# Dropping the landing rule in front of the expert-row gathers of a hybrid encoder block

## The chip, the cores and the metric

The kernel runs on all 8 cores of one Trainium2 chip. Each core computes 64 of the 512 tokens by itself; no core sends anything to another. The metric is the time on the device in microseconds, taken from the slowest core, lower is better.

## The reference, cut to what matters

One encoder block: a token mixer (a Mamba-2 part and a sparse attention part), then PEER, a retrieval of single-neuron experts. The change is in PEER. Each token has 8 heads, each of which picks 16 of 16384 experts; an expert is a row of `u` and a row of `v`, both 1024 wide, float32.

```python
def peer_ffn(h, w_q, subkeys, u, v):
    ...
    s1 = jnp.einsum("thd,hnd->thn", q[..., :half], sk[:, 0])
    s2 = jnp.einsum("thd,hnd->thn", q[..., half:], sk[:, 1])
    v1, i1 = lax.top_k(s1, PEER_TOPK)
    v2, i2 = lax.top_k(s2, PEER_TOPK)
    ...
    g = jax.nn.softmax(sc, axis=-1).astype(h.dtype)
    ...
        act = jax.nn.gelu(jnp.einsum("thkd,td->thk", u[ee], hh), approximate=False)
        return jnp.einsum("thk,thkd->td", gg * act, v[ee])
```

## The kernel before

**Up to PEER.** SyncE streams weights of 512 KB each through a ring of 8 buffers, TensorE multiplies, and the other engines prepare operands and read results out. This part ends at about 351 us in the profile. GpSimd's program is in order: its share of the weights' preparation first, then the gathers.

**The rows of the experts.** A core has 64 tokens and 8 heads. The two halves of the heads lie on the two halves of the 128 partitions, so partition p of a tile belongs to one token and one of two heads. The picks are numbered by *slot*: 4 pairs of heads x 16 picks = 64 slots (SLOTS). A slot needs, on each of the 128 partitions, one expert's row of `u` and one of `v`. `u` and `v` lie side by side in HBM as one table UV, 2048 numbers (8 KB) a row. One gather (an indirect DMA that GpSimd issues) fetches one slot: 128 rows, 1.05 MB. The last 8 slots (56 to 63, from APART on) are fetched in two halves, U and V apart, 0.52 MB each.

**The order of the gathers** is the list GATHERS, 72 entries, numbered n from 0: n = 0 to 47 are whole rows of slots 0 to 47, 48 to 55 the U halves of slots 56 to 63, 56 to 63 the whole rows of slots 48 to 55, and 64 to 71 the V halves of slots 56 to 63. Gather n goes into buffer n % NB; NB is 15. Each buffer has its own semaphore `row_in` for the landing.

**What follows a landing.** VectorE forms the dot product of the U half with the token's vector (`products`, L1297, an operation it writes as CUSTOM_DVE_ANT_0), in batches of 4 slots. ScalarE then applies GELU to the four results (L783), VectorE multiplies in the softmax weights (L1309), ScalarE writes a placing matrix for each slot (`place`, L790), and TensorE multiplies the V half by it and sums in `bank[2]` (L1793, four matmul records a slot). With that the buffer is used: TensorE raises `row_used`, in order of slots. For the 8 slots whose halves are apart, the U buffer is used when VectorE has its dot product (`dot_done`). The placing of slots 56 to 63 comes last of all, behind slot 55. At the end VectorE scales and adds (L1323, L1324) and the result goes out.

**Where the indices come from.** VectorE picks them in sets of 8 slots (`idx_ready`): sets 1 to 4 ahead of the first dot product, sets 5 and 6 after the batch of slots 12 to 15, sets 7 and 8 after that of slots 28 to 31.

**What a gather waits for** on GpSimd, in this order: its index set, where it is the first of one; the landing of an earlier gather, by AHEAD (7 in front for the first 48 gathers, 5 in front for the others); for n = 11 the end of the query products, as buffers 11 to 14 lie in the ring of the weights; and from n = 15 on the last use of the buffer.

Of the kernel before, what the change touches and what calls it, by code (L numbers as in the profile page):

```python
# [64 lines left out]
WHOLE = APART - 8  # L65
GATHERS = [("UV", s) for s in range(WHOLE)] + [("U", s) for s in range(APART, SLOTS)]
# [4 lines left out]
DOT_ORDER = {s: i for i, s in enumerate(sorted(U_AT, key=U_AT.get))}  # L71
FOUR = 4
BATCHES = [s // FOUR for s in DOT_ORDER if s % FOUR == 0]
AHEAD = [7 if n < WHOLE else 5 for n in range(len(GATHERS))]

FIRST_ROUNDS = 6

# [68 lines left out]
def build(nc, A):  # L146
# [122 lines left out]
    NB, OVER_RING = len(row_kb), len(row_kb) - RING // 2  # L269
# [3 lines left out]
    with ctx:  # L273
        bank = [ctx.enter_context(nc.psum_tensor(f"bank{i}", [P, 512], F)) for i in range(8)]

        def sem(name):
            return ctx.enter_context(nc.semaphore(name))
# [4 lines left out]
        row_in = [sem(f"row_in{i}") for i in range(NB)]  # L282
# [47 lines left out]
        def unit(u):  # L330
            if u in KV_UNITS:
                return kvw[:, u[1]]
            return side[SIDE.index(u)][:] if u in SIDE else ring[:, UNIT_AT[u] % RING]

        def wait_unit(eng, u):

            if u in SIDE:
                eng.wait_ge(side_in, 16 * len(SIDE))
                return
            if u in KV_UNITS:  # L340

                eng.wait_ge(x_in[u[1]], 32)
                return
            i = UNIT_AT[u]
            eng.wait_ge(unit_in[i % RING], 16 * (i // RING + 1))
# [77 lines left out]
        @block.gpsimd  # L423
        def _(pool):
            step = Steps(pool, pool_step)
            for t, v in ((eps, EPS), (ident, 0.0), (ones, 1.0), (tri, 1.0), (after, 1.0), (fold, 0.0)):
                step(pool.memset(t[:], v))
            step(pool.iota(iota16[:], [[1, PK]], base=0, channel_multiplier=0, allow_small_or_imprecise_dtypes=True))
            step.wait()

            step(pool.affine_select(out=ident[:], in_=ident[:], compare_op=ALU.not_equal, fill=1.0, base=0,
                                    pattern=[[-1, P]], channel_multiplier=1))
            step(pool.affine_select(out=tri[:], in_=tri[:], compare_op=ALU.is_ge, fill=0.0, base=0,
                                    pattern=[[1, P]], channel_multiplier=-1))
            step(pool.affine_select(out=after[:], in_=after[:], compare_op=ALU.is_gt, fill=0.0, base=0,
                                    pattern=[[-1, P]], channel_multiplier=1))

            for off in (0, 64, -64):
                step.wait()
                step(pool.affine_select(out=fold[:], in_=fold[:], compare_op=ALU.not_equal, fill=1.0, base=off,  # L440
                                        pattern=[[-1, P]], channel_multiplier=1))
            step.wait()
            pool.sem_inc(consts_made, 1)


            def low_part(u):

                m = SPLIT[u]
                pool.wait_ge(w_hi, m + 1)
                pool.tensor_tensor(wlo[m % 2][:], unit(u), whi[:, m % 2].bitcast(F), ALU.subtract).then_inc(w_lo, 1)  # L450

            for u in UNITS:
                if u in SPLIT:
                    low_part(u)
                elif u in ROW_ORDER:
                    row, k = u[1] // NK, u[1] % NK
                    if k == 0:
                        wait_unit(pool, u)  # L460

                        if row >= 2:
                            pool.wait_ge(row_mm, row - 1)
                        elif row:
                            pool.wait_ge(tp_done, 9)
                            pool.wait_ge(cb_done, 1)
                        else:
                            pool.wait_ge(mod_mm, NK // 2 + 1)
                        pool.tensor_scalar(ada[row % 2][:], unit(u), cT[:, 0:1], 0.0, ALU.mult, ALU.add).then_inc(row_added, 1)
                    else:  # L470
                        pool.wait_ge(row_scaled, ROW_ORDER[u] - row)
                        pool.wait_ge(row_added, ROW_ORDER[u])
                        pool.tensor_tensor(ada[row % 2][:], ada[row % 2][:], unit(u), ALU.add).then_inc(row_added, 1)  # L473


            for n, (table, s) in enumerate(GATHERS):
                if table != "V" and s % 8 == 0:

                    pool.wait_ge(idx_ready, s // 8 + 1)
                far = AHEAD[n]  # L480
                if n >= far:

                    pool.wait_ge(row_in[(n - far) % NB], 16 * ((n - far) // NB + 1))
                if n == OVER_RING:

                    pool.wait_ge(pq_done, QH)
                if n >= NB:
                    freed, old = GATHERS[n - NB]
                    if freed == "U":
                        pool.wait_ge(dot_done, DOT_ORDER[old] + 1)  # L490
                    else:
                        pool.wait_ge(row_used, old + 1)
                if table == "UV":
                    pool.indirect_dma_start(out=rows[n % NB][:].rearrange("p h d -> p (h d)"), out_offset=None, in_=A["UV"],  # L494
                                            in_offset=bass.IndirectOffsetOnAxis(ap=idx[:, s:s + 1], axis=0)
                                            ).then_inc(row_in[n % NB], 16)
                else:

                    h = "UV".index(table)
                    pool.indirect_dma_start(out=rows[n % NB][:, h], out_offset=None, in_=A["UV"].rearrange("n (h d) -> (n h) d", h=2),  # L500
                                            in_offset=bass.IndirectOffsetOnAxis(ap=idx2[:, h, s - APART:s - APART + 1], axis=0)
                                            ).then_inc(row_in[n % NB], 16)
# [1390 lines left out]
```

## Time and profile before

| | |
|---|---|
| three runs, us | 577.48, 578.20, 565.02 (median 577.48) |
| the profiled execution, us | 565.31 |
| its slowest core's span (core 7), us | 563.6 |
| spans of the cores, us | 551.6 to 563.6 |
| busy share of the span: TensorE, VectorE, ScalarE, GpSimd | 72%, 56%, 39%, 40% |
| gathered by GpSimd's queue | 10368 packets, 67.11 MB |
| loaded by SyncE's queue | 24912 packets, 89.76 MB |

The span is the time from the first to the last instruction of the slowest core. Times in rows of the trace count from the start of that span. Granted clock (PEclk) is the share of TensorE's full clock that the chip allowed. "DMA share" is the mean busy share of the core's 16 DMA engines in a stretch.

### The profile page before, as it was taken

To read this page: it belongs to the slowest core of one execution; us is meant where nothing else is said; L and a number is where in the kernel's file an instruction comes from. 1 tells how busy PE (TensorE), PEld (TensorE's weight loads), DVE (VectorE), ACT (ScalarE), POOL (GpSimd) and SP (SyncE) were. 2 spreads that over 40 slices of the span, in tenths; PEclk is the share of its full clock that TensorE was granted. 3 is DMA by queue.
4 is the path that set the end of the run, shared out by engine and by line. 5 is a ranking of instruction groups with operands and counts; after the bars stand their busy time and mean duration, and the time that the engine had idled before them with its cause. 6 is when DMAs were issued, how large, how long until landed. Compare 5 with 4: busy or idle time off the path is not lost.

```text
span 563.6 us, 6382 instructions; the slowest of 8 cores (551.6 to 563.6 us)
## 1 busy us (share of the span) xinstructions
PE 406.2 (72%) x2220; PEld 230.0 (41%) x2220; DVE 317.1 (56%) x780; ACT 217.3 (39%) x377; POOL 226.5 (40%) x141
## 2 busy tenths in 40 slices
PE   0779998999979999999999999233445542334057
PEld 0437874567636566566574556111111110011012
DVE  2566565789877563464353235964495378447430
ACT  3345353584724697779724213220121012001010
POOL 1000111152965578568700000545634453348651
PEclk9998999999989999999999999768667676977569
DMA  7999629783598958759887996899999999999994
GB/s 200 332 326 332 183 83 297 219 295 144 161 324 261 305 199 315 232 190 293 261 287 247 332 321 237 258 338 336 337 343 335 336 331 341 336 331 319 335 338 174
DMA packets 35312, 157.29 MB, mean 279 GB/s; under 512 B 4048, under 2 KB 4176, under 8 KB 27984
## 3 DMA queue, kind: packets, MB, share of 16 engines
q1 hardware_dynamic: 24912, 89.76, 49.3%
q0 software_dynamic: 10368, 67.11, 35.3%
q8 instruction: 18, 0.29, 0.2%
q14 instruction: 14, 0.11, 0.1%
HBM read 156.60 MB, written 0.26 MB: 278 GB/s over the span
## 4 chain that ended last, share of the span: by engine, by line
PE 42%; DMA 32%; DVE 9%; issue 6%; ACT 5%; POOL 5%; SPq 0%; DVEq 0%; POOLq 0%; ACTq 0%
DMA row<-UV,idx 24%; PE bank L1464 12%; PE bank L1353 7%; PE bank L1793 4%; PE bank L1408 3%; DMA ring<-units 3%; POOL row L494 3%; PE bank L1562 3%; DMA kvw<-kv 3%; DMA xT<-xT 2%; POOL ada L473 2%; PE bank L1687 1%; PE bank L1447 1%; PE bank L1550 1%; ACT ring L658 1%
## 5 line engine op out<-in xcount | busy, mean ns | idle before, releaser
L1793 PE MATMUL bank<-row,place 128*64 128x512 f32 x256 | 83.3, 813 | 119.1 <-ACT place L790 119.1
L494 POOL DMA_INDIRECT row<-UV,idx x56 | 79.3, 1416 | 145.7 <-DVE idx L1257 71.2
L1297 DVE CUSTOM_DVE_ANT_0 row<-row,h 128x1024 f32<-128x1024 f32 x64 | 77.5, 1224 | 72.2 <-DMA row<-UV,idx 71.9
L450 POOL TENSOR_TENSOR wlo<-ring,whi 128x1024 fp32r<-128x1024 f32 x20 | 47.4, 2370 | 132.2 <-ACT whi L529 132.2
L1793 PEld LDWEIGHTS bank<-row,place 128*64 128x64 f32 x256 | 23.0, 187 | 178.8 <-ACT place L790 139.6
L473 POOL TENSOR_TENSOR ada<-ada,ring 128x1024 f32<-128x1024 f32 x28 | 67.8, 2422 | 23.8 <-ACT ring L658 21.3
L975 DVE SCALAR_TENSOR_TENSOR cacc<-bank,pack,cacc 128x511 f32<-128x511 f32 (+2 forms) x60 | 44.9, 749 | 38.7 <-ACT cacc L596 36.7
L1464 PE MATMUL bank<-hTh,whi 128*128 128x512 f32 x160 | 64.6, 404 | 0.0
L1464 PE MATMUL bank<-hTh,wlo 128*128 128x512 f32 x160 | 62.5, 390 | 0.0
L1464 PE MATMUL bank<-hTl,whi 128*128 128x512 f32 x160 | 62.5, 390 | 0.0
L783 ACT ACTIVATE gel<-dots 128x4 f32<-128x4 f32 x16 | 3.3, 206 | 135.5 <-DVE dots L1297 135.5
L1353 PE MATMUL bank<-ring,h_last 128*64 128x512 f32 (+1 forms) x192 | 43.0, 576 | 4.1 <-DMA ring<-units 4.1
L1464 PEld LDWEIGHTS bank<-hTh,whi 128*128 128x128 f32 x160 | 30.0, 188 | 19.3 <-issue 13.6
L500 POOL DMA_INDIRECT row<-UV,idx x16 | 24.9, 1555 | 21.9 <-DMA row<-UV,idx 11.4
L1464 PEld LDWEIGHTS bank<-hTh,wlo 128*128 128x128 f32 x160 | 30.0, 188 | 6.6
L1464 PEld LDWEIGHTS bank<-hTl,whi 128*128 128x128 f32 x160 | 30.1, 188 | 5.7
L658 ACT ACTIVATE ring<-ring,cT 128x1024 f32<-128x1024 f32 x28 | 30.5, 1139 | 2.3 <-DMA ring<-units 2.3
L529 ACT ACTIVATE whi<-ring 128x1024 fp32r<-128x1024 f32 x20 | 21.0, 1051 | 19.0 <-DMA ring<-units 19.0
L1105 DVE TENSOR_TENSOR xdec<-bank,wS 128x128 f32<-128x128 f32 x64 | 14.0, 281 | 19.7 <-PE bank L1575 16.2
L596 ACT ACTIVATE cacc<-bank,pack 128x512 f32<-128x512 f32 x20 | 15.5, 773 | 17.8 <-PE bank L1464 17.7
L1353 PEld LDWEIGHTS bank<-ring,h_last 128*64 128x64 f32 x192 | 12.6, 138 | 21.3 <-issue 14.1
L790 ACT ACTIVATE place<-fold,coef 128x64 f32<-128x64 f32 x64 | 17.2, 337 | 6.6 <-DVE coef L1309 4.1
(345 smaller groups left out, 636.0 us busy)
## 6 DMA issues: line engine op xcount, KB each, us to landing
ring<-units SPq DMA_DIRECT2D x149, 512.0 KB, 7.1
side<-side SPq DMA_DIRECT2D x7, 512.0 KB, 7.9
xT<-xT SPq DMA_DIRECT2D x4, 512.0 KB, 9.6
kvw<-kv SPq DMA_DIRECT2D x4, 512.0 KB, 15.2
row<-UV,idx POOLq DMA_INDIRECT x72, 21.1
rows<-rows SPq DMA_DIRECT2D x1, 1024.0 KB, 9.9
gssd<-g_ssd SPq DMA_DIRECT2D x1, 512.0 KB, 5.8
rows<-rows SPq DMA_DIRECT2D x1, 512.0 KB, 7.1
```

What stands on the lines that cost most here:

```text
L450: pool.tensor_tensor(wlo[m % 2][:], unit(u), whi[:, m % 2].bitcast(F), ALU.subtract).then_inc(w_lo, 1)
L473: pool.tensor_tensor(ada[row % 2][:], ada[row % 2][:], unit(u), ALU.add).then_inc(row_added, 1)
L494: pool.indirect_dma_start(out=rows[n % NB][:].rearrange("p h d -> p (h d)"), out_offset=None, in_=A["UV"], in_offset=bass.IndirectOffsetOn ...
L500: pool.indirect_dma_start(out=rows[n % NB][:, h], out_offset=None, in_=A["UV"].rearrange("n (h d) -> (n h) d", h=2), in_offset=bass.Indire ...
L529: act.activation(whi[:, m % 2], unit(u), ACT.Copy).then_inc(w_hi, 1)
L658: act.activation(unit(("row", j)), unit(("row", j)), ACT.Copy, scale=cT[:, j % NK:j % NK + 1]).then_inc(row_scaled, 1)
L790: act.activation(place[:, s % 8], fold[:, 0:OWN], ACT.Copy, scale=coef[:, s:s + 1]).then_inc(placed, 1)
L975: ins = dve.scalar_tensor_tensor(cacc[:, n % 2, k:], bank[n % 2][:, 0:T - k], convw[:, m, 3 - k:4 - k], cacc[:, n % 2, k:], ALU.mult, ALU.add)
L1297: dve.tensor_tensor_reduce(out=r, in0=r, in1=h2[:], scale=1.0, scalar=0.0, op0=ALU.mult, op1=ALU.add, accum_out=dots[:, s:s + 1]).then_inc ...
L1353: ins = pe.matmul(lo_hi(b, h)[:, 0:width], lhs(k), w[:, a, h], start=(k == 0), stop=(k == n * units - 1))
L1464: ins = pe.matmul(bank[n % 2][:], w[:, k], a[:, k], start=(k == 0 and i == 0), stop=(k == NK - 1 and i == 2))
L1793: ins = pe.matmul(lo_hi(bank[2], h), place[:, s % 8], rows[n % NB][:, 1, CW * h:CW * h + CW], start=(s == 0), stop=(s == SLOTS - 1))
```

## The change

Gone are the list AHEAD and the wait that used it. A gather then waits for its index set, for the end of the query products (n = 11), and from n = 15 on for the last use of its buffer.

```diff
 FOUR = 4
 BATCHES = [s // FOUR for s in DOT_ORDER if s % FOUR == 0]
-AHEAD = [7 if n < WHOLE else 5 for n in range(len(GATHERS))]
...
                 if table != "V" and s % 8 == 0:

                     pool.wait_ge(idx_ready, s // 8 + 1)
-                far = AHEAD[n]
-                if n >= far:
-
-                    pool.wait_ge(row_in[(n - far) % NB], 16 * ((n - far) // NB + 1))
                 if n == OVER_RING:

                     pool.wait_ge(pq_done, QH)
```

The instructions and their order stay on every engine; only what they wait for changes. GpSimd's program around gathers 6 to 11 reads as follows before, a row for each gather, with the buffer it writes (row_173 to row_187 are the 15 buffers) and the semaphores it waits for:

```order
L494 DMA row_179<-UV,idx 128x2048
L494 DMA row_180<-UV,idx 128x2048 [waits row_in0]
L494 DMA row_181<-UV,idx 128x2048 [waits row_in1,idx_ready]
L494 DMA row_182<-UV,idx 128x2048 [waits row_in2]
L494 DMA row_183<-UV,idx 128x2048 [waits row_in3]
L494 DMA row_184<-UV,idx 128x2048 [waits pq_done,row_in4]
```

and after:

```order
L489 DMA row_179<-UV,idx 128x2048
L489 DMA row_180<-UV,idx 128x2048
L489 DMA row_181<-UV,idx 128x2048 [waits idx_ready]
L489 DMA row_182<-UV,idx 128x2048
L489 DMA row_183<-UV,idx 128x2048
L489 DMA row_184<-UV,idx 128x2048 [waits pq_done]
```

The `row_in` waits are gone; `idx_ready` and `pq_done` are left. Further back, from gather 15 on, where `row_used` is waited for as well, before:

```order
L494 DMA row_173<-UV,idx 128x2048 [waits row_used,row_in8]
L494 DMA row_174<-UV,idx 128x2048 [waits row_used,row_in9,idx_ready]
L494 DMA row_175<-UV,idx 128x2048 [waits row_used,row_in10]
L494 DMA row_176<-UV,idx 128x2048 [waits row_used,row_in11]
L494 DMA row_177<-UV,idx 128x2048 [waits row_used,row_in12]
```

and after:

```order
L489 DMA row_173<-UV,idx 128x2048 [waits row_used]
L489 DMA row_174<-UV,idx 128x2048 [waits row_used,idx_ready]
L489 DMA row_175<-UV,idx 128x2048 [waits row_used]
L489 DMA row_176<-UV,idx 128x2048 [waits row_used]
L489 DMA row_177<-UV,idx 128x2048 [waits row_used]
```

Here `row_used` is what each of them is left with, and the index set where one begins.

## Rows read from the trace of the kernel before

**Rows 1.** The page, its part 2: the span in 40 equal slices, DMA share and GB/s.
```profile
DMA  7999629783598958759887996899999999999994
GB/s 200 332 326 332 183 83 297 219 295 144 161 324 261 305 199 315 232 190 293 261 287 247 332 321 237 258 338 336 337 343 335 336 331 341 336 331 319 335 338 174
```

**Rows 2.** GpSimd's whole-row gathers (L494): duration, idle time ahead, issue to landing.
```profile
L494 POOL DMA_INDIRECT row<-UV,idx x56: 933/1572/1803, 351.0 to 530.7; - x56
...
  DMA row<-UV,idx: 59.7, 39
  PE bank L1793: 11.9, 5
...
DMA to landing us min/median/max: 7.4/21.4/22.7
```

**Rows 3.** The page, its part 4: the chain that ended last, by line.
```profile
DMA row<-UV,idx 24%; PE bank L1464 12%; PE bank L1353 7%; PE bank L1793 4%; PE bank L1408 3%; DMA ring<-units 3%; POOL row L494 3%; PE bank L1562 3%; DMA kvw<-kv 3%; DMA xT<-xT 2%; POOL ada L473 2%; PE bank L1687 1%; PE bank L1447 1%; PE bank L1550 1%; ACT ring L658 1%
```

**Rows 4.** Busy time by stretch, core 7; last three columns PEclk, DMA share, GB/s.
```profile
360.00:364.00 4.00, 0.00 (x0) 0.00 (x0) 3.73 (x20) 0.00 (x0) 1.61 (x2) 0.50 1.00 283
382.00:502.00 120.00, 54.34 (x160) 14.74 (x160) 68.00 (x183) 18.63 (x58) 55.74 (x37) 0.72 0.99 336
512.00:528.00 16.00, 2.60 (x10) 0.52 (x6) 9.93 (x17) 0.41 (x2) 10.94 (x9) 0.71 1.00 313
528.00:545.00 17.00, 6.16 (x16) 1.62 (x16) 6.58 (x13) 1.27 (x5) 10.01 (x6) 0.60 0.99 335
548.00:555.00 7.00, 7.00 (x28) 2.10 (x26) 0.00 (x0) 2.68 (x10) 2.81 (x3) 0.81 1.00 383
555.00:556.00 1.00, 1.00 (x6) 0.28 (x4) 0.00 (x0) 0.00 (x0) 0.00 (x0) 1.00 0.30 119
556.00:557.00 1.00, 1.00 (x8) 0.39 (x6) 0.00 (x0) 0.00 (x0) 0.00 (x0) 1.00 0.09 25
557.00:558.00 1.00, 1.00 (x8) 0.31 (x6) 0.00 (x0) 0.00 (x0) 0.00 (x0) 1.00 0.00 0
```

**Rows 5.** VectorE in order of time: start, duration, operation, [idle before, releaser].
```profile
381.41 1.23 DVE L1297 CUSTOM_DVE_ANT_0 row<-row,h 128x1024 f32<-128x1024 f32 x1 [1.64 <-DMA row<-UV,idx]
...
457.98 0.22 DVE L1309 SCALAR_TENSOR_TENSOR coef<-gel,gsm,gex 128x4 f32<-128x4 f32 x1 [0.27 <-ACT gel L783]
...
469.28 1.22 DVE L1297 CUSTOM_DVE_ANT_0 row<-row,h 128x1024 f32<-128x1024 f32 x1
...
545.50 1.23 DVE L1297 CUSTOM_DVE_ANT_0 row<-row,h 128x1024 f32<-128x1024 f32 x1 [1.77 <-DMA row<-UV,idx]
...
559.68 0.69 DVE L1323 TENSOR_TENSOR outh<-bank,rows 128x512 f32<-128x512 f32 x1 [12.45 <-PE bank L1793]
560.41 0.69 DVE L1324 TENSOR_TENSOR outh<-outh,x 128x512 f32<-128x512 f32 x1
```

**Rows 6.** TensorE in order of time, the first and the last stretch of L1793.
```profile
373.40 5.18 PE L1793 MATMUL bank<-row,place 128*64 128x512 f32 x16 [16.17 <-ACT place L790]
...
547.67 11.96 PE L1793 MATMUL bank<-row,place 128*64 128x512 f32 x48 [6.22 <-ACT place L790]
```

**Rows 7.** GpSimd in order of time: gathers 0, 7, 14, 15 and 71.
```profile
351.04 1.13 POOL L494 DMA_INDIRECT row<-UV,idx  x1 [71.15 <-DVE idx L1257]
...
359.69 0.94 POOL L494 DMA_INDIRECT row<-UV,idx  x1 [0.27 <-issue]
...
381.64 1.80 POOL L494 DMA_INDIRECT row<-UV,idx  x1 [1.08 <-DMA row<-UV,idx]
384.48 1.80 POOL L494 DMA_INDIRECT row<-UV,idx  x1 [1.03 <-DMA row<-UV,idx]
...
550.79 0.94 POOL L500 DMA_INDIRECT row<-UV,idx  x1 [0.32 <-DMA row<-UV,idx]
```

**Rows 8.** Busy time by stretch as in rows 4, but of core 6.
```profile
548.00:552.00 4.00, 3.72 (x18) 0.90 (x14) 0.24 (x1) 0.00 (x0) 0.00 (x0) 1.00 0.05 22
```

## The prediction

> **What bounds the kernel now.** I read the page first, then the waits of GpSimd, then its gathers one by one, then the DMA share by stretch. The page's slices [rows 1] split the span in two. Up to slice 25 the DMA engines are busy on and off. From slice 26 to the last but one they are at 9 tenths or more and move 313 to 343 GB/s by stretch. That last third is the gather stage: 72 gathers, 67.11 MB, issued between 351.0 and 550.8 us.
>
> By the waits alone this stage seems to be held by the rule that is given up. GpSimd idles 59.7 us ahead of whole-row gathers on "DMA row" and 11.9 us on "PE bank" [rows 2]; the half-row gathers add smaller sums of the same kind. The chain of waits gives 24% of the span to "DMA row<-UV,idx", and it runs through the issue of gathers, 3% for that line [rows 3]. A gather takes 21.4 us in the median from issue to landing [rows 2].
>
> The DMA share tells it another way. Between 382 and 502 us the 16 DMA engines are busy 0.99 of the time, and they stay at 0.99 to 1.00 up to 555 us [rows 4]. So the 21.4 us are not a latency that more gathers in flight would hide: they are seven transfers standing in one queue. One transfer follows from two landings. The dot product of slot 7 starts as its row lands, at 381.41, and that of the 64th gather (slot 55) at 545.50 [rows 5]. Between them land gathers 8 to 63 (counted from 0): 40 whole, 8 halves, 8 whole, which is 52 whole ones of 1.049 MB in 164.09 us. That is **3.16 us for each**, or 332 GB/s. Seven of them are 22.1 us, close to the 21.4 that was read. An empty queue lands a gather in as little as 7.4 us [rows 2], so seven in flight could have carried one each 7.4/7 = 1.1 us if latency were the limit. It isn't; the transfers are.
>
> The end hangs on the landing of slot 55. Its dot product starts at 545.50; TensorE gets its first placing matrix of that batch and begins at 547.67, works 11.96 us through the last 12 slots, and VectorE's two last operations start at 559.68 and 560.41 [rows 5, 6]. The eight V halves behind it (4.2 MB) have landed by about 556 to 557 us: the rate falls from 383 to 119 to 25 GB/s and then to nothing [rows 4]. They are some 2 us ahead of TensorE's last slot, so TensorE, released by slot 55, ends last.
>
> **The change part by part.** The list AHEAD and one wait per gather go: 65 waits on a landing (gathers 7 to 71). No instruction is added, none changes its place on any queue, and bytes, buffers and the order of the gathers stay. What is left is the index wait, the one on pq_done, and the wait for the buffer's last use.
>
> *What is released.* Gathers 0 to 7 start 1.2 us apart already, up to 359.69 [rows 7]: nothing is gained there. Gathers 8 to 14 need no used buffer and would follow at once; 8 needs the second index set. Gather 14 is issued at 381.64 now and would be at about 368 to 370. From 15 on, gather n waits until TensorE has used the V half of the one 15 in front. Slot 0 is used about 374.7 (373.40 plus a quarter of the 5.18 us that four slots take) [rows 6], against 384.48 for gather 15 now [rows 7]: 10 us earlier. In steady work slots are used in fours: the last row of a batch lands, some 2.2 us later TensorE starts (545.50 to 547.67), and each slot takes about 1.3 us. Gather 4b+15 is thus issued 3.5 us after landing 4b+3 and lands 12 transfers after it: 12 x 3.16 - 3.5 = 34.4 us, and the fourth of that batch about 40 us. So **the time from issue to landing should rise from 21.4 to some 34 to 40 us**, and nothing arrives sooner. This is the whole of the change: waiting moves from GpSimd into the DMA queue.
>
> *Does the queue ever run dry without the rule?* Its deepest gap is where VectorE picks indices between two batches, 457.98 to 469.28 us, 11.3 us without a dot product [rows 5]. Slot 4b is then used about 20 us after landing 4b-1: 1.5 for the last dot, 11.3, four dots of 1.2, 1 to TensorE, 1.3 for its first slot. In that time 6.3 transfers pass. Gathers up to 4b+14 are issued, up to 4b+5 landed, so about 9 are in flight, 28 us of work. Cost: 0. If that cover were gone, each microsecond without a transfer would be a microsecond at the end.
>
> *GpSimd's issue.* Gathers take GpSimd 0.93 to 1.80 us each [rows 2]; they are not on the path as long as one takes less than 3.16 us. Issuing in fours changes nothing of that. VectorE's dots take 1.23 us next to it as before. Cost: 0.
>
> *The half rows.* Between 512 and 528 us the rate is 313 GB/s against 336 before and 335 after it [rows 4], with the share at 1.00. If five gathers in front (half of them small) were too short a queue, the change gives it back: 16 x (1 - 313/336) = 1.1 us. The share of 1.00 says no engine was idle, so I take 0 and keep -1.1 as an end. The upper end, for issue in fours, is in the rivals.
>
> *The tail.* The last gather is issued about 537 instead of 550.79 us [rows 7], and has 2 us to spare already. Gain: 0, and 0 behind slot 55 too.
>
> Sum: 0, with -1.1 to about +2 (half a transfer either way on the last landings). The profiled execution took 565.31 us with a span of 563.6. **Forecast 565.0 us.** Three runs are shown, 565.02, 577.48 and 578.20; the profiled one stands by the fastest. The median of 577.48 is 2.2% above it, and the changed kernel may show times as far apart.
>
> The Trainium skill ("DMA: Bandwidth & Descriptors", section "Queues, rings and completion order") says that each DMA engine takes descriptors of a ring in the ring's order. The landings here agree: they come in issue order, about three microseconds apart. By that rule a gather queued sooner behind the same work lands no sooner, the same 0.
>
> **The rivals.** *Same, as above:* 565 us, 561 to 568. Chance 0.85.
>
> *Slower, because gathers that are issued close together are moved more slowly.* The trace has two such places. Gathers 0 to 7 go out 1.2 us apart [rows 7], and at 360 to 364 us, when they are moved, the rate is 283 GB/s at a share of 1.00. Another run of quick issues lies at 507 to 520 us, where the rate is 313 [rows 4]. Without the rule all gathers go out in fours with up to 14 queued. If the whole stage ran at 313 instead of 336, it would take 164 x (336/313 - 1) = 12.1 us more: 577 us; at 283 it would be 31 us more. It decides once the stage's rate falls under some 315 GB/s (11.3 us). Against it: seven stay queued after 368 us too, and the rate is 336 [rows 4]; at the first place the cores are just entering the stage, at the second the packets are half as large. Chance 0.09.
>
> *Slower through one lagging engine.* The skill's same page (section "Latency and other measured facts") calls DMA engines 7 and 15 usually slower under GpSimd's descriptors. As a mechanism here: a gather has landed when the slowest engine has its share; the rule keeps the others at most seven transfers (22 us) in front of it, and without it they could take bandwidth from it for up to 14. That would show at the end as a long thin tail. Here the rate falls from 383 to 25 GB/s within 2 us [rows 4], so the lag is about 2 us of the 22 that the rule allows; the rule isn't what holds them together. With 11.3 us more of lag or over, 577 us. Chance 0.02.
>
> *Faster, because the chain of waits is right.* If the time between a landing and the next issue were on the path, the whole share of that GpSimd line, 3% of 563.6 = 17 us, could go: 548 us. Against it stands a share of 0.99 all through [rows 4]. Chance 0.02.
>
> *Faster through a higher rate.* The engines can move more: 383 GB/s at 548 to 555 us, when the last stage of core 6 was over, which moved 22 GB/s at 548 to 552 [rows 4, 8]. If a deeper queue brought that with all cores at work, 164 x (1 - 332/383) = 22 us would go: 543 us. With seven queued the rate is 336, from 528 us on with five it is 335 [rows 4], so depth doesn't seem to buy rate, and I give it 0.02. By the skill ("HBM Reference", "Specifications (TRN2)") two cores share a stack and get some 358 GB/s each; an estimate by that page is 164 x (1 - 332/358) = 12 us at best, 553 us.
>
> **How the numbers follow.** A measurement of this kernel can tell about 2% (11 us) from no change. Faster by more: 0.04 (the last two rivals). Slower by more: 0.09, most of the two slower rivals; the rest of their 0.11 ends short of 2%. Within 2%: 0.87. The time is that of the likeliest case, 565. The range is 560 to 579: its own 561 to 568, below it part of a small gain in rate, above it the slower rivals at 577 and the 578.2 that the kernel before shows in one of its runs.
>
> **What the changed profile would show.** Right: GpSimd's waits on "DMA row" ahead of gathers gone, waits on TensorE (L1793's matmuls) and, for the last V halves, VectorE in their place; median issue to landing 34 to 40 us; gather 15 issued near 375; DMA share still 0.98 to 1.00 and 330 to 338 GB/s between 382 and 545 us; slot 55's dot product at 545.5 within 2 us. Wrong: a rate that moves by over 2% in that stretch either way (issue in fours costs or pays), stretches of a share under 0.9 (the queue ran dry), or a last V half that lands after TensorE asks for it.

## The result, and the profile after

| | before | after |
|---|---|---|
| median of 20 runs each, us | 563.21 | 566.01 |
| profiled execution's slowest core (core 7), span, us | 563.6 | 562.0 |
| ratio after / before, 95% interval | | 1.0048 (1.0031 to 1.0064) |

The changed kernel is slower by 0.48%, 2.7 us. That is within the 2% that I called no change, and within the range, but clear of noise at 20 runs, and I had forecast a change of 0. Some executions of either kernel, two of the first three of before (577.48 and 578.20) among them, are disturbed and some per cent longer, and the ratio compares undisturbed ones alone.

The stretch up to the gathers differs from one execution to the next (they begin at 351.0 us in the profile before, at 347.5 in the one after), so spans hide the effect. From the first gather to the end core 7 took 212.5 us before (351.04 to 563.58) and 214.6 after (347.48 to 562.04). In the mean over the eight cores it is 211.9 and 212.4, so these two profiles alone don't give the size of the loss; the 20 runs do.

The page's part 2 of the kernel after, DMA share and GB/s in 40 slices, answers to [rows 1]. The gather stage looks as it did, except for the last slice, 84 GB/s where it was 174:

```profile
DMA  8999729774798778668798995999999999999992
GB/s 218 331 341 320 238 73 283 240 229 149 214 328 264 246 283 294 203 218 271 263 321 239 331 323 182 307 343 341 338 336 343 332 336 349 334 328 331 341 350 84
```

GpSimd's gathers after, whole rows (L489) and halves (L495), answer to [rows 2]: what its idle time ahead ended with, and issue to landing. The waits on "DMA row" are gone, waits on TensorE stand in their place. The median to landing went from 21.4 to 33.1 us for whole rows, and is 29.8 for halves:

```profile
L489 POOL DMA_INDIRECT row<-UV,idx x56: 932/937/1960, 347.5 to 512.9; - x56
...
  PE bank L1788: 70.1, 21
...
DMA to landing us min/median/max: 18.9/33.1/37.1
```
```profile
L495 POOL DMA_INDIRECT row<-UV,idx x16: 932/937/1902, 475.5 to 535.1; - x16
...
  PE bank L1788: 23.2, 5
...
DMA to landing us min/median/max: 28.1/29.8/30.1
```

The chain of waits by line, of the page after, answers to [rows 3]. "DMA row" fell from 24% to 20%, and the gather line of GpSimd (3%) has left the listed lines; the time did not follow:

```profile
DMA row<-UV,idx 20%; PE bank L1459 11%; PE bank L1348 7%; DMA ring<-units 4%; PE bank L1788 4%; DVE row L1292 3%; PE bank L1403 3%; DMA kvw<-kv 3%; PE bank L1557 3%; POOL ada L472 2%; DMA xT<-xT 2%; PE bank L1682 1%; PE bank L1722 1%; PE bank L1545 1%
```

Busy time by stretch of the kernel after, core 7, columns as in [rows 4] (the stretch and its length, busy us and instructions of TensorE, its weight loads, VectorE, ScalarE and GpSimd, then granted clock, DMA share and GB/s):

```profile
382.00:502.00 120.00, 50.61 (x154) 13.49 (x150) 67.75 (x182) 17.35 (x53) 48.08 (x41) 0.73 0.99 338
512.00:528.00 16.00, 0.00 (x0) 0.00 (x0) 7.88 (x14) 0.20 (x1) 8.80 (x9) 0.63 1.00 328
528.00:545.00 17.00, 5.61 (x18) 1.62 (x20) 7.71 (x14) 1.97 (x8) 0.93 (x1) 0.70 0.99 344
545.00:548.00 3.00, 3.00 (x8) 0.91 (x10) 0.00 (x0) 1.87 (x8) 0.00 (x0) 0.50 0.99 403
548.00:549.00 1.00, 1.00 (x4) 0.24 (x2) 0.00 (x0) 0.35 (x1) 0.00 (x0) 0.50 0.80 328
549.00:550.00 1.00, 1.00 (x4) 0.24 (x2) 0.00 (x0) 0.00 (x0) 0.00 (x0) 0.50 0.58 229
550.00:551.00 1.00, 1.00 (x6) 0.38 (x4) 0.00 (x0) 0.35 (x1) 0.00 (x0) 0.85 0.49 188
551.00:552.00 1.00, 1.00 (x8) 0.37 (x6) 0.00 (x0) 0.35 (x1) 0.00 (x0) 1.00 0.27 111
552.00:553.00 1.00, 1.00 (x8) 0.34 (x6) 0.00 (x0) 0.00 (x0) 0.00 (x0) 1.00 0.11 45
```

Two things are to be seen. The queue never runs dry and the rate of the long stretch is the same (338 GB/s against 336). But the end has changed shape: before, the rate fell from 383 to 25 GB/s within 2 us [rows 4]; now it falls over five, 328, 229, 188, 111, 45. Some of the 16 DMA engines are done while others still have work. That is the thin tail that the prediction named for its rival of a lagging engine.

The trace shows it directly. Each gather raises its semaphore by 16, in 16 single steps, as many as the core has DMA engines. I read each step as one engine being through with its share; the trace holds the 16 moments, without the engine's name. I call the time from the first to the last of the 16 the *spread*. Means over the 8 cores, by gather (those with 16 recorded moments), read from one profiled execution of each kernel of this study (e1 to e12 are the experiments of the next section):

```
gather             8   24   40   48   50   52   54   55   56   60   63   66   71
before           1.4  1.8  2.1  2.1  2.7  2.8  2.1  2.2  2.1  2.0  1.9  2.6  2.2
after            1.6  1.7  1.8  2.0  2.6  3.7  4.8  5.4  5.6  5.8  5.7  6.0  5.8
e1_late_rule     1.3  1.6  2.0  2.2  2.7  2.5  1.6  1.8  2.0  1.8  1.9  2.7  2.6
e2_early_rule    1.4  1.7  2.0  2.1  3.0  4.1  5.0  5.5  6.2  6.4  6.5  6.4  6.2
e3_u_rule        1.4  1.7  2.0  2.2  2.7  3.3  2.2  2.2  2.1  2.2  2.2  2.8  3.4
e4_tail_rule     1.9  1.8  1.8  2.0  2.8  4.0  4.7  4.2  2.2  2.3  2.2  2.4  2.3
e5_whole_free    1.6  1.7  1.6  1.8  1.8  1.7  1.7  1.8  1.7  1.9  1.7
e6_whole_rule    1.8  1.9  1.9  1.9  1.9  1.8  2.1  2.0  1.9  1.8  1.7
e7_tables_free   1.7  2.1  2.3  2.4  3.0  3.3  3.9  3.9  4.2  4.2  4.3  4.9  4.5
e8_tables_rule   1.6  1.7  1.9  2.0  2.4  2.3  1.8  1.9  1.8  1.6  1.7  2.6  1.9
e9_v_rule        1.4  1.8  1.8  2.1  2.6  3.9  5.1  5.7  5.9  6.3  5.9  4.3  1.5
e10_one_wait     1.6  1.8  2.1  2.4  2.9  3.6  4.1  4.0  1.8  2.3  2.1  2.8  4.0
e11_nine         1.5  1.9  1.9  2.4  2.7  4.1  5.2  6.0  6.3  6.3  6.2  6.1  6.1
e12_three        1.6  1.9  2.0  1.4  1.2  1.4  1.2  1.4  1.7  1.3  1.0  1.3  1.5
```

After the change the engines stay together through the 48 whole rows, drift apart while the eight U halves (48 to 55) are moved, and stay apart. Gather 63, slot 55, on which the end hangs, has landed when its slowest engine has. Its last moment lies 1.1 us behind the mean of its 16 before, and 3.3 us after (means over the cores).

### The profile page after: what moved, and what is told of

Read it like the earlier page. It is cut to its first block, busy times and chain, and to the rows that moved or that the text cites. A ratio compares the mean times of both kernels' runs of the same rounds, so it can differ in the third digit from the quotient of the medians.

```text
span 562.0 us, 6329 instructions; the slowest of 8 cores (551.7 to 562.0 us)
## 1 busy us (share of the span) xinstructions
PE 403.8 (72%) x2220; PEld 228.7 (41%) x2220; DVE 315.9 (56%) x780; ACT 217.1 (39%) x377; POOL 201.5 (36%) x141
## 4 chain that ended last, share of the span: by engine, by line
PE 40%; DMA 29%; DVE 16%; ACT 7%; issue 2%; another core or an unknown queue 2%; POOL 2%; SPq 0%; DVEq 0%; ACTq 0%; POOLq 0%
DMA row<-UV,idx 20%; PE bank L1459 11%; PE bank L1348 7%; DMA ring<-units 4%; PE bank L1788 4%; DVE row L1292 3%; PE bank L1403 3%; DMA kvw<-kv 3%; PE bank L1557 3%; POOL ada L472 2%; DMA xT<-xT 2%; PE bank L1682 1%; PE bank L1722 1%; PE bank L1545 1%
## 5 line engine op out<-in xcount | busy, mean ns | idle before, releaser
L489 POOL DMA_INDIRECT row<-UV,idx x56 | 62.6, 1118 | 154.1 <-DVE idx L1252 71.4
L495 POOL DMA_INDIRECT row<-UV,idx x16 | 16.8, 1050 | 26.1 <-PE bank L1788 23.2
L591 ACT ACTIVATE cacc<-bank,pack 128x512 f32<-128x512 f32 x20 | 15.4, 772 | 17.6 <-PE bank L1459 17.4
L1348 PEld LDWEIGHTS bank<-ring,h_last 128*64 128x64 f32 x192 | 12.6, 138 | 21.0 <-issue 14.1
```

The lines of the kernel that those rows point to most:

```text
L1348: ins = pe.matmul(lo_hi(b, h)[:, 0:width], lhs(k), w[:, a, h], start=(k == 0), stop=(k == n * units - 1))
```

## The experiments

All kernels compute the whole block. "Ratio" is against the kernel before, on the same chip, with its 95% interval; the edits are shown against the kernel before too. The first four split the rule by stage. The theory (A in the texts below): the loss is made where rows are fetched in halves. The rival B: gathers issued close together move more slowly, which was the prediction's own likelier case of a slowdown. A rival C, in the texts of e1 and e2, has the loss spread evenly.

**e1: the rule for gathers 48 to 71 alone.**

```diff
-AHEAD = [7 if n < WHOLE else 5 for n in range(len(GATHERS))]
+AHEAD = [0 if n < WHOLE else 5 for n in range(len(GATHERS))]
...
-                if n >= far:
+                if far and n >= far:
```

> The rule is kept (5 in front) for gathers 48 to 71 alone, and dropped for 0 to 47. Theory A: the cost of the change is made where the rows are fetched in halves. There the 16 DMA engines drift apart when nothing holds them to the slowest: in the traces the 16 landings of a whole-row gather 56 to 63 lie 2.0 us apart on average before (mean over 8 cores) and 5.7 us after, while for gathers 32 to 47 they are 2.1 and 1.8 us apart. So this kernel should be at 0.997 to 1.001 of the time before, with 2 to 3 us of spread for gathers 56 to 63. Rival B (gathers issued in fours, or 8 to 14 at once at the start, move more slowly): the time is lost in the long first stretch, so this kernel stays at 1.003 to 1.006 like the changed one. Rival C (the last stretch is neutral and the loss is spread evenly): 1.002 to 1.004.

Ratio 1.0004 (0.9988 to 1.0020), spread 1.9 us at gather 63. Its slowest core, 6, by stretch, columns as above, keeps near its rate up to the last microsecond of its transfers:

```profile
549.00:550.00 1.00, 1.00 (x6) 0.28 (x4) 0.00 (x0) 0.49 (x2) 0.00 (x0) 1.00 1.12 389
550.00:551.00 1.00, 1.00 (x8) 0.35 (x6) 0.00 (x0) 0.20 (x1) 0.00 (x0) 1.00 0.82 328
551.00:552.00 1.00, 1.00 (x8) 0.35 (x6) 0.00 (x0) 0.00 (x0) 0.00 (x0) 1.00 0.73 299
552.00:553.00 1.00, 1.00 (x6) 0.28 (x4) 0.00 (x0) 0.00 (x0) 0.00 (x0) 1.00 0.16 53
```

The whole first stretch may be free: quick issue and a deep queue of whole rows cost nothing that can be told from 0 (at most 0.2%). B falls; C wanted 1.002 to 1.004 and falls with e2.

**e2: the rule for gathers 0 to 47 alone.** The list reads `[7 if n < WHOLE else 0 ...]`, with the same guard (so too in e3 to e12).

> The rule is kept (7 in front) for gathers 0 to 47 alone, and dropped for 48 to 71, where rows come in halves and the last whole ones follow. Theory A: all of the loss is here: 1.003 to 1.006 of the time before, spread of the 16 landings of gathers 56 to 63 at 5 to 8 us. Rival B (quick issue in the first stretch costs): 0.999 to 1.001. Rival C (even): 1.001 to 1.003.

Ratio 1.0054 (1.0037 to 1.0072), spread 6.5 us at gather 63. All of the loss is here. The tail of its slowest core, core 1, runs on for four slices:

```profile
551.00:552.00 1.00, 1.00 (x6) 0.38 (x4) 0.00 (x0) 0.00 (x0) 0.00 (x0) 0.50 0.76 307
552.00:553.00 1.00, 1.00 (x6) 0.27 (x4) 0.00 (x0) 0.35 (x1) 0.00 (x0) 0.50 0.29 119
553.00:554.00 1.00, 1.00 (x6) 0.28 (x4) 0.00 (x0) 0.35 (x1) 0.00 (x0) 0.97 0.07 29
554.00:555.00 1.00, 1.00 (x6) 0.28 (x4) 0.00 (x0) 0.35 (x1) 0.00 (x0) 1.00 0.06 25
555.00:556.00 1.00, 1.00 (x8) 0.41 (x6) 0.00 (x0) 0.00 (x0) 0.00 (x0) 1.00 0.13 37
```

The two kernels measure the price as well. Counted from the first gather, in the mean over 8 cores, the 16 moments of gather 63 have their mean at 190.5 us in both, so the same bytes have moved as fast; the last of the 16 is at 191.7 in e1 and at 194.5 in e2. That is 2.8 us, 0.50% of 563, and the two ratios differ by 0.50%. It is one profile of each, but the others fall the same way: the last moment of gather 63 is at 191.2 to 192.0 us in e1, e3, e4, e8 and e10, which keep the rule or a wait at the halves or right behind them, and at 193.5 to 194.5 in after, e2, e9 and e11 (e7, whose halves lie elsewhere, is at 192.1).

**e3: for gathers 48 to 55 alone**, `[5 if WHOLE <= n < APART else 0 ...]`.

> The rule (5 in front) holds for gathers 48 to 55 alone, the eight U halves; the whole rows 56 to 63 and the V halves behind are free. Theory A with the drift made while the U halves are moved and the queue behind them is deep: holding 48 to 55 back leaves 56 to 63 free to pile up behind them (they wait only for used buffers, which come free some 10 us later), so most of the drift may still come: spread for 56 to 63 of 3 to 6 us, ratio 1.001 to 1.005. If the U halves' own depth makes it, spread is 2 to 3 us and the ratio 0.998 to 1.001. Rival B: 1.003 to 1.006 with a spread of 2 to 3 us.

Ratio 0.9993 (0.9978 to 1.0009), spread 2.2 us at gather 63: the second of the two readings, the U halves' own depth makes the drift. Eight waits do all that 65 did.

**e4: for gathers 56 to 71 alone**, `[5 if n >= APART else 0 ...]`.

> The rule (5 in front) holds for gathers 56 to 71 alone; the U halves 48 to 55 are free, and are issued some 20 us before they are moved. Theory A with the drift made behind the U halves (a deep queue of gathers 56 and up while the halves move): the rule cuts that queue, spread for 56 to 63 is 2 to 3 us and the ratio 0.998 to 1.001. If the depth of the U halves themselves makes the drift, the spread is 4 us or more at gather 55, and falls again behind it: ratio 1.000 to 1.003. Rival B: 1.003 to 1.006.

Ratio 1.0012 (0.9995 to 1.0029). The spread grows to 4.7 us at gather 54, as in the changed kernel, and is 2.2 at gather 56, where the rule begins. This is the second of its readings too: 4.2 us at gather 55, and a fall behind it. The drift is made by the U halves in a deep queue (e3, e4), but it can be met in either place, by a queue that is short when the halves move (e3) or behind them, before slot 55's row (e4); the interval of e4 doesn't tell 0 from 0.2%.

My reading of how the rule brings the engines together is that the fast ones run out of work until the slow ones are through. A sign of it can be seen: core 4 of e4, where the held gathers begin, in stretches of 2 us:

```profile
508.00:510.00 2.00, 2.00 (x8) 0.47 (x4) 1.64 (x3) 0.00 (x0) 0.00 (x0) 0.62 1.04 385
510.00:512.00 2.00, 0.38 (x2) 0.00 (x0) 1.28 (x4) 0.21 (x1) 1.31 (x1) 1.00 0.84 303
512.00:514.00 2.00, 0.00 (x0) 0.00 (x0) 1.00 (x2) 0.00 (x0) 1.80 (x1) 0.74 0.85 221
```

From 160 to 165 us behind the first gather the mean share over the eight cores is 0.93 to 0.98 in the six kernels with halves that hold gathers back there with five in front (before, e1, e3, e4, e8, e10), and 1.00 to 1.01 in the five that don't, or with nine (after, e2, e7, e9, e11). The share counts a packet's time in the stretch in which it starts and can pass 1. The dips are small: e10's is 0.07 x 5 = 0.4 us of work, while the lag of the slowest engine behind the mean shrinks there from 2.2 us at gather 55 to 1.1 at gather 56. What closes the rest is not shown.

**e5 and e6: no halves at all**, all 64 slots as whole rows in order of slots, e5 without waits on landings, e6 with 7 in front. This leaves 64 gathers of the same bytes.

```diff
-APART = SLOTS - 8
-WHOLE = APART - 8
-GATHERS = [("UV", s) for s in range(WHOLE)] + [("U", s) for s in range(APART, SLOTS)]
-GATHERS += [("UV", s) for s in range(WHOLE, APART)] + [("V", s) for s in range(APART, SLOTS)]
+APART = SLOTS
+WHOLE = APART
+GATHERS = [("UV", s) for s in range(SLOTS)]
...
-AHEAD = [7 if n < WHOLE else 5 for n in range(len(GATHERS))]
+AHEAD = [0 for n in range(len(GATHERS))]   # e6: 7
```

> All 64 slots are fetched as whole rows in order of slots (no U and V halves, 64 gathers, the same bytes), and no gather waits for a landing. TensorE's last slots then follow the last landing: the end comes about 12.5 - 12 + a few us later than before, an estimate of 2 to 6 us for the loss of the halves, in this kernel and in its partner with the rule alike. Theory A (halves make the 16 engines drift apart, and only there the rule is worth something): the spread of the 16 landings stays at 1.5 to 2.5 us up to the last gather, and the time is within 0.2% of the partner's. If a deep queue alone makes the engines drift: spread of 5 us and more at gathers 56 to 63 here, and the partner is 0.4% or more faster.

> The partner: all 64 slots as whole rows, each gather waits for the landing of the seventh in front. Theory A: spread 1.5 to 2.5 us and a time within 0.2% of the kernel without the rule. If depth alone makes the drift: 0.4% or more faster than it.

Ratios 1.0055 (1.0032 to 1.0078) without the rule and 1.0043 (1.0027 to 1.0059) with it: both 2 to 3 us slower than before, the size expected for the loss of the halves at the end, and not told apart from each other. The spread is 1.7 us at gather 63 in both, though the queue is as deep in e5 as in the changed kernel. The gathers by the DMA view, count and median us from issue to landing, of e5:

```profile
row<-UV,idx POOLq DMA_INDIRECT x64, 33.3
```

and of e6:

```profile
row<-UV,idx POOLq DMA_INDIRECT x64, 21.2
```

A deep queue of whole rows drives nothing apart. The drift needs the halves as well as the depth.

**e7 and e8: the halves from tables of their own**, e7 without the rule, e8 with it.

```diff
+        "Uhalf": a["peer_u"][0], "Vhalf": a["peer_v"][0],
...
-                    pool.indirect_dma_start(out=rows[n % NB][:, h], out_offset=None, in_=A["UV"].rearrange("n (h d) -> (n h) d", h=2),
-                                            in_offset=bass.IndirectOffsetOnAxis(ap=idx2[:, h, s - APART:s - APART + 1], axis=0)
+                    pool.indirect_dma_start(out=rows[n % NB][:, h], out_offset=None, in_=A[table + "half"],
+                                            in_offset=bass.IndirectOffsetOnAxis(ap=idx[:, s:s + 1], axis=0)
```

> The changed kernel (no waits on landings), but the halves of slots 56 to 63 are read from two tables of their own, in which rows of 4 KB lie one behind the other, instead of from the first or second 4 KB of every 8 KB of the common table. Packets, bytes and order are the same. D1 (the drift comes from where the halves lie: one side of every 8 KB): spread for gathers 56 to 63 falls to 2 to 3 us and the ratio to 0.998 to 1.001. D2 (it comes from packets half as large): spread 5 to 8 us as in the changed kernel and 1.003 to 1.006.

> The kernel before with its rule, the halves read from two tables of their own. It tells what the tables do by themselves. D1: halves are moved at the same 336 GB/s as whole rows, ratio 0.995 to 0.999 (up to 1.1 us at the U halves, as much at the V halves). D2: no change, 0.999 to 1.001, spread 2 to 3 us.

e7: 1.0000 (0.9979 to 1.0021), spread 4.3 us at gather 63, between the two forecasts. e8: 1.0020 (0.9989 to 1.0050), spread 1.7 us; the tables bring nothing by themselves. So rows of 4 KB make the engines drift even where they lie one behind the other, and part of the drift comes with taking one side of every 8 KB: the kernels that read the common table without the rule have 5.7 to 6.5 us at gather 63. Why either does is open. The interval of e7 lies below that of the changed kernel, so the smaller drift is worth something. But this pair doesn't show a price of the drift that is left: the last moment of gather 63 is 0.8 us later in e7 than in e8 (192.1 and 191.3 us behind the first gather), or 0.14%, and the measured ratios lie the other way, with intervals too wide to tell.

**e9: for gathers 64 to 71 alone**, the V halves, `[5 if n >= WHOLE + 16 else 0 ...]`.

> The rule (5 in front) holds for gathers 64 to 71 alone, the eight V halves at the end. Theory A says that the loss is the lateness of slot 55's row (gather 63), which lands last on the slowest of the 16 DMA engines: the rule comes too late for it. Spread at gathers 56 to 63 stays at 5 to 7 us and the ratio at 1.003 to 1.006; only behind gather 63 does the spread fall. If the loss were at the V halves (they land too late for TensorE), the ratio would be 0.998 to 1.001.

Ratio 1.0035 (1.0013 to 1.0056), as theory A expected; the spread is 5.9 us at gather 63 and 1.5 at gather 71. Bringing the engines together behind slot 55 doesn't help: the loss is the landing of slot 55, not of the V halves.

**e10: one wait**, gather 56 for the landing of gather 51, `[5 if n == APART else 0 ...]`.

> One wait of the rule alone is kept: gather 56 waits for the landing of gather 51. Theory A: that one wait is enough to bring the 16 engines together behind the U halves, since gathers 56 and up are held until the slowest engine is through gather 51. Spread 4 to 5 us at gather 54, 2 to 3 us at 56 to 63; ratio 0.998 to 1.002. If the rule acts gather by gather, the spread comes back to 5 us or more by gather 63, and the ratio is 1.003 to 1.006.

Ratio 0.9998 (0.9977 to 1.0019). The spread is 4.0 us at gather 55, 1.8 at 56 and 2.1 at 63. GpSimd in order of time, core 1, gathers 55 to 57:

```profile
494.90 1.12 POOL L500 DMA_INDIRECT row<-UV,idx  x1 [7.27 <-PE bank L1793]
509.91 1.30 POOL L494 DMA_INDIRECT row<-UV,idx  x1 [13.89 <-DMA row<-UV,idx]
511.48 1.37 POOL L494 DMA_INDIRECT row<-UV,idx  x1 [0.27 <-issue]
```

One wait, which leaves GpSimd idle for 13.89 us with nothing else to do, gives back all that the change lost, within the interval.

**e11 and e12: how deep.** From gather 48 on with 9 and with 3 in front.

> The rule from gather 48 on with 9 in front instead of 5, none before 48. Nine halves are some 14 us of transfer, more than the 5 to 8 us by which the engines drift when free, so theory A expects the rule to bind little while the halves move: spread at 56 to 63 of 4 to 6 us, ratio 1.001 to 1.005. If any pacing by landings were enough (its being there, not its depth), spread 2 to 3 us and 0.998 to 1.001.

> The rule from gather 48 on with 3 in front, none before 48. Three halves are 4.7 us of transfer, and an empty queue needs up to 7.4 us from issue to landing: the queue should run dry while the halves move. Expected: spread at most 2 us, DMA share under 0.9 somewhere between 505 and 525 us and behind 545, ratio 1.002 to 1.010. If the rule costs nothing at any depth: 0.998 to 1.001.

Nine: 1.0037 (1.0012 to 1.0061), spread 6.2 us, a little over the 4 to 6 expected and no better than no rule. Three: 1.0080 (1.0049 to 1.0111), spread 1.0 us at gather 63, the tightest of all, and the slowest kernel. Its core 1 by stretch, DMA share and GB/s at the end of each row:

```profile
500.00:505.00 5.00, 2.41 (x6) 0.77 (x8) 3.83 (x7) 1.27 (x5) 3.79 (x3) 0.50 0.63 179
505.00:510.00 5.00, 2.77 (x12) 0.66 (x8) 2.60 (x5) 0.20 (x1) 3.06 (x3) 0.93 0.78 279
510.00:515.00 5.00, 0.00 (x0) 0.00 (x0) 2.77 (x6) 0.00 (x0) 3.09 (x3) 0.75 0.85 245
```

The queue runs dry among the halves. (The 7.4 us of the text above are the shortest time from issue to landing in the kernel before, not the longest.) Five in front is between the two: few enough to hold the engines together, enough to keep the mean share of the stretch above at 0.93 or more.

No version here is faster than the kernel before; e1, e3 and e10, and e4 as far as its interval tells, equal it with fewer waits.

## Why the prediction was wrong

**Right.** The transfers bound the stage, and no gather landed sooner for having been issued sooner: the queue went from seven to about eleven deep (33.1/3.16 = 10.5), and 382 to 502 us moved 338 GB/s where it had moved 336 [rows 4]. The queue didn't run dry. GpSimd's waits on landings turned into waits on TensorE. Time from issue to landing was forecast to rise to 34 to 40 us and rose to 33.1, just under. VectorE was also named as a releaser for the last V halves, and does not appear (the view of L495 above has TensorE alone). Gather 15 was forecast 23.7 us behind the first. On cores 0 to 3 it is 24.4 to 24.6 behind; GpSimd in order of time of core 3, whose first gather is at 343.5:

```profile
367.90 0.94 POOL L489 DMA_INDIRECT row<-UV,idx  x1 [5.83 <-PE bank L1788]
```

On cores 4 to 7 it is 28.4 to 29.3 behind; these are the cores on which ScalarE stalls as the gathers begin (last section), so this forecast holds for one half of the cores only. Slot 55's dot product was forecast at 545.5 within 2 us and starts at 542.74; counted from the first gather it is 195.3 us after and 194.5 before. The chain of waits misled as I said: its GpSimd share went and nothing was gained. The rival of quick issue was given 0.09; e1 shows its price to be 0 within 0.2%. The rival of a higher rate with depth falls too (338 against 336). Its remark on core 6 isn't shown by [rows 8]: each core's times count from its own start.

**The step that failed** is the one on the lagging engine: "so the lag is about 2 us of the 22 that the rule allows; the rule isn't what holds them together". The rule is what holds them together, at the halves: the spread at gather 63 is 1.9 us with it and 5.7 without. Two things are wrong in the step. The 22 us are seven whole rows; where halves move, the rule is five halves, 5 x 1.58 = 7.9 us. Of these the landing, GpSimd's issue and the way to the engines take a part (an empty queue lands a gather in 7.4 us at the least [rows 2]), so my reading is that an engine some 4 to 5 us in front has nothing left to do; the dips of the share under e4 speak for it. e12 shows the same from the other side: with three halves (4.7 us) the share falls to 0.63. And the lag of 2 us that I read off the tail was a lag under the rule; a view of the kernel that has the rule cannot show what is there without it. The spread rises in the kernel before too, to 2.8 us at gather 52, and falls back: the stage where the rule works could be seen in its trace, had I looked at the 16 moments and not at the mean share. The rival's own size, 11 us or more, was far too large, and the forecast time of 565.0 us lies near the measured 566.01 partly by luck: it was taken from a before of 565.02, and the median of 20 is 563.21.

**The terms.** The change was summed to 0, of which "the tail: 0, and 0 behind slot 55 too" was the missing one. Slot 55's last moment fell from 1.1 to 3.3 us behind the mean of its 16: 2.2 us, 0.39% of 563, against the measured 0.48% (0.31 to 0.64). Counted from the first gather, though, that last moment is at 193.0 us in the profile before and 193.5 after, 0.5 us apart, as the profile before is behind already when the whole rows end (mean moment of gather 47 at 153.6 us, against 152.0 to 152.8 in all other kernels). So the 2.2 us compare the engines within a gather, and e1 against e2, 2.8 us, is the cleaner price. The delay passes on to the end unchanged: from the start of slot 55's dot product to TensorE's end it is 15.0 us before and 14.9 after in the mean over the cores. VectorE in order of time of the kernel after, core 7, answers to [rows 5]:

```profile
542.74 1.22 DVE L1292 CUSTOM_DVE_ANT_0 row<-row,h 128x1024 f32<-128x1024 f32 x1 [1.77 <-DMA row<-UV,idx]
...
558.14 0.69 DVE L1318 TENSOR_TENSOR outh<-bank,rows 128x512 f32<-128x512 f32 x1 [13.67 <-PE bank L1788]
```

and TensorE's last stretch, answering to [rows 6]:

```profile
544.91 13.18 PE L1788 MATMUL bank<-row,place 128*64 128x512 f32 x48 [6.54 <-ACT place L785]
```

On this core TensorE ends 15.4 us behind the start of that dot product, and 14.1 before; its granted clock stayed at 0.50 up to 550 us this time. The means above differ by 0.1 us, so this is core 7's own and no part of the loss.

**The small gain at the half rows** (up to 1.1 us) was rightly taken as 0. Between 512 and 528 us core 7 moved 328 GB/s after the change, 313 before [rows 4], but that is one core of one execution, and the same stretch holds other gathers, as they begin 3.6 us earlier after. The mean of gather 63's 16 moments is at 190.5 us both with the rule at the halves (e1) and without (e2): no rate was gained.

The Trainium skill calls DMA engines 7 and 15 usually slower than the others ("DMA: Bandwidth & Descriptors", "Latency and other measured facts"), and the rival came from there. The rival was right in kind, but no run here shows that it is those two, as the traces don't name the engine. For gather 63 in core 7 after the change the 16 moments run from 535.6 to 542.7 us with five of them past 541 and the others spread over the time before, so in this gather it isn't one or two engines behind fourteen.

## What to carry to other kernels

A consumer waits for the last of a transfer's 16 completions, and a queue that the mean share shows as full can hide engines that have run apart (share 0.99, spread 5.7 us here): look at the first and the last of the 16, and at how steeply the rate falls at the very end. Think of a limit on transfers in flight in microseconds of queued work, and try it on both sides. Here three halves (4.7 us) ran dry, five (7.9 us) held the engines together, and nine (14.2 us) didn't. One wait, placed behind the transfers that cause the drift and before the one that something waits for, did as much here as a rule for every transfer. And what is read off a kernel that has a rule is read under that rule: the lag of 2 us was no measure of the lag without it.

## What the runs showed of the hardware that I had not expected

- Gathers of 4 KB rows let the 16 DMA engines drift from 2.0 us apart (gather 48) to 5.6 (gather 56) within eight gathers of 0.52 MB when the queue was deep, while 64 gathers of 8 KB rows at the same depth kept them at 1.7 us (e5). From tables in which the 4 KB rows lie one behind the other the drift was 4.3 us (e7).
- Once apart, the engines with a full queue did not come together by themselves: 5.6 us at gather 56, 5.8 at gather 71. One wait took 4.0 us to 1.8 (e10).
- In all 14 profiles of this study, with the rule and without, ScalarE waits once for 8 to 13 us just as the gathers begin, on the four cores of one die (0 to 3 before, 4 to 7 after), for nothing that the trace shows. It doesn't go by the rule: e1 to e4, run on one chip, have it on cores 4 to 7, and e5 to e12, on two other chips, on cores 0 to 3. The waits between 335 and 375 us of core 7 after, who waited for what, us in total, times, longest:

```profile
ACT sc L762 <- remote: 13.2, 1, 13.2
...
POOL row L489 <- remote: 3.6, 1, 3.6
```

  The second row is gather 11, which waits for the query products. Gather 15 comes some 4 us later on these cores than on the others, but nothing of that can be seen at the end (e1 has the same 13.2 us and stands at 1.0004, and the share from 382 us on is 0.99 in core 7). What it is stays open.
